# First guess of a norm's inverse root: ScalarE's exp(-ln(v)/2) in place of VectorE's reciprocal of a square root

## What was changed

ScalarE computes exp(-0.5 ln v) by two activations, and VectorE's reciprocal goes; the Newton step stays. ScalarE's table sets are loaded by explicit instructions: one set that holds both functions at the start and after each gate's Ln, and the plain logarithm's set ahead of each gate's Ln. The compiler places no load of its own any more.

```diff
-        def deviation(norm):
+        def first_guess(norm):
             i = ORDER[norm]
             act.wait_ge(var_done, i + 1)
-            nc.scalar.activation(dev[:, i % 2, :], var[:, i % 2, :], ACT.Sqrt).then_inc(dev_done, 1)
+            nc.scalar.activation(dev[:, i % 2, :], var[:, i % 2, :], ACT.Ln).then_inc(log_done, 1)
+            act.wait_ge(log_done, i + 1)
+            nc.scalar.activation(dev[:, i % 2, :], dev[:, i % 2, :], ACT.Exp, scale=-0.5).then_inc(guess_done, 1)
...
             for k, (dst, src, func, scale, add) in enumerate(steps):
+                if func == ACT.Ln:
+                    act.preload_act_table_set("natural_log")
                 op = nc.scalar.activation(dst[rows, :], src, func, scale=scale, bias=add)
...
+            act.preload_act_table_set("natural_log_exp_and_others")
+
+        act.preload_act_table_set("natural_log_exp_and_others")
         for i in range(2 * KC):
...
         def inverse(norm, out):
 
             i = ORDER[norm]
-            dve.wait_ge(dev_done, i + 1)
-            v = var[:, i % 2, :]
-            link(nc.vector.reciprocal(root[:, :], dev[:, i % 2, :]))
-            link(nc.vector.tensor_tensor(rough[:, :], root[:, :], root[:, :], ALU.mult))
+            dve.wait_ge(guess_done, i + 1)
+            v, guess = var[:, i % 2, :], dev[:, i % 2, :]
+            link(nc.vector.tensor_tensor(rough[:, :], guess, guess, ALU.mult))
             link(nc.vector.tensor_tensor(rough[:, :], rough[:, :], v, ALU.mult))
             link(nc.vector.tensor_scalar(rough[:, :], rough[:, :], -0.5, 1.5, ALU.mult, ALU.add))
-            link(nc.vector.tensor_tensor(out, root[:, :], rough[:, :], ALU.mult))
+            link(nc.vector.tensor_tensor(out, guess, rough[:, :], ALU.mult))
...
             act.wait_ge(dev_in, t + 1)
-            nc.scalar.activation(small[:, DEV2, t:t + 1], small[:, VAR2, t:t + 1], ACT.Sqrt).then_inc(dev_done, 1)
+            guess = small[:, GUESS2, t:t + 1]
+            nc.scalar.activation(guess, small[:, VAR2, t:t + 1], ACT.Ln).then_inc(log_done, 1)
+            act.wait_ge(log_done, t + 1)
+            nc.scalar.activation(guess, guess, ACT.Exp, scale=-0.5).then_inc(guess_done, 1)
...
         def last_inverse(t):
-            var, dev, r, a = (small[:, k, t:t + 1] for k in (VAR2, DEV2, ROOT2, ROUGH2))
-            dve.wait_ge(dev_done, t + 1)
-            link(nc.vector.reciprocal(r, dev))
-            link(nc.vector.tensor_tensor(a, r, r, ALU.mult))
+            var, guess, r, a = (small[:, k, t:t + 1] for k in (VAR2, GUESS2, ROOT2, ROUGH2))
+            dve.wait_ge(guess_done, t + 1)
+            link(nc.vector.tensor_tensor(a, guess, guess, ALU.mult))
             link(nc.vector.tensor_tensor(a, a, var, ALU.mult))
             link(nc.vector.tensor_scalar(a, a, -0.5, 1.5, ALU.mult, ALU.add))
-            nc.vector.tensor_tensor(r, r, a, ALU.mult).then_inc(root_done, 1)
+            nc.vector.tensor_tensor(r, guess, a, ALU.mult).then_inc(root_done, 1)
```

More of the change, by code:

```diff
@@ L172, in project @@
     steps = sb("steps", [P, 4, BT])
-    root, rough, kr_a, kr_b = (steps[:, i, :] for i in range(4))
+    rough, kr_a, kr_b = (steps[:, i, :] for i in range(1, 4))
     lat_raw, lat_sq = sb("lat_raw", [P, 2, BT]), sb("lat_sq", [P, 2, BT])
@@ L201, in project @@
     sums_done, lat_sums_done, q_sums_done = sem("sums_done"), sem("lat_sums_done"), sem("q_sums_done")
-    var_done, dev_done = sem("var_done"), sem("dev_done")
+    var_done, log_done, guess_done = sem("var_done"), sem("log_done"), sem("guess_done")
     rstd_t_done, lm_read, k_read, v_read, q_read = (sem("rstd_t_done"), sem("lm_read"), sem("k_read"),
@@ L455, in _ @@
             if i == KC + 2:
-                deviation(("x", 0))
-        deviation(("x", 1))
+                first_guess(("x", 0))
+        first_guess(("x", 1))
         for q in range(QTR):
@@ L470, in _ @@
                 nc.scalar.activation(ql_sq[:, :, :], ql_raw[:, :, :], ACT.Square).then_inc(q_lat_squared, 1)
-            deviation(("x", n))
+            first_guess(("x", n))
             latent_square(n)
@@ L476, in _ @@
             if n == 2:
-                deviation(("lat", 1))
-                deviation(("q", 0))
+                first_guess(("lat", 1))
+                first_guess(("q", 0))
             read_values(n, 0)
             if n + 1 == LAST:
-                deviation(("x", LAST))
-            deviation(("lat", n))
+                first_guess(("x", LAST))
+            first_guess(("lat", n))
             if n + 1 == LAST:
@@ L488, in _ @@
         high_keys(LAST, 0)
-        deviation(("lat", LAST))
+        first_guess(("lat", LAST))
         high_keys(LAST, 1)
@@ L1727, in finish @@
                                                  sem("h_ready"))
-    summed, factor_done, y_done, final_in, dev_in, dev_done = (
-        sem("summed"), sem("factor_done"), sem("y_done"), sem("final_in"), sem("dev_in"), sem("dev_done"))
+    summed, factor_done, y_done, final_in, dev_in, log_done, guess_done = (
+        sem("summed"), sem("factor_done"), sem("y_done"), sem("final_in"), sem("dev_in"), sem("log_done"),
+        sem("guess_done"))
     scaled, dve_step, stored = sem("scaled"), sem("dve_step"), sem("stored")
     gained, root_done, act_scaled = sem("gained"), sem("root_done"), sem("act_scaled")
-    SUM, MEAN, FACTOR, REST2, VAR2, DEV2, ROOT2, ROUGH2 = range(8)
+    SUM, MEAN, FACTOR, REST2, VAR2, GUESS2, ROOT2, ROUGH2 = range(8)
     A, B, C = range(FT - 3, FT)
```

## What the kernel has to compute

```python
def _rmsnorm(x, g):
    xf = x.astype(jnp.float32)
    y = xf * lax.rsqrt(jnp.mean(xf * xf, axis=-1, keepdims=True) + EPS)
    return (y * g.astype(jnp.float32)).astype(x.dtype)

h = _rmsnorm(x, g_mix)
p = h @ w_in                      # q, k, v, f_logit, q_lat, kv_lat, k_rope
log_f = jax.nn.log_sigmoid(f_logit + b_f)
cq  = _rmsnorm(q_lat, g_q) @ w_q_up
ckv = _rmsnorm(kv_lat, g_kv) @ w_kv_up
x = x + attention(...) @ w_o
x = x + square(relu(_rmsnorm(x, g_mlp) @ w_ff1)) @ w_ff2
return _rmsnorm(x, g_final)
```

## Baseline

| what | value |
|---|---|
| time, 3 runs | 691.2, 692.35, 692.36 us; median 692.35 |
| profiled execution | span 690.5 us on cores 6 and 7, the slowest; 682.9 us on core 2; 686.4 to 687.4 us on the others |
| busy | PE 96%, DVE 72%, ACT 47%, POOL 14% |
| square root, L408 | 18 x 418 ns, and 8 table loads of 1283 ns |
| gates, L444 | 16 table loads of 1283 ns |
| reciprocal, L540 | 18 x 1752 ns |
| longest TensorE waits before 290 us | 10.0 us for the first weights, then 5.9 us in two waits for `p_wk_lo` of L514 (the longer 3.6 us) |

### Its profile

How to read it: one execution, slowest core, us unless ns; L and a number is a source line. 1 busy time by engine, 2 the same in 40 slices (tenths; PEclk the granted TensorE clock), 3 DMA queues, 4 the chain that set the end, 5 groups by cost and what they waited for, 6 DMA issues and landing times.

```text
span 690.5 us, 10904 instructions; the slowest of 8 cores (682.9 to 690.5 us)
## 1 busy us (share of the span) xinstructions
PE 660.9 (96%) x4230; PEld 577.4 (84%) x4230; DVE 495.3 (72%) x842; ACT 323.1 (47%) x509; POOL 95.3 (14%) x73
## 2 busy tenths in 40 slices
PE   4879999999999999999999999999999999999995
PEld 4878989989899898688888876768788889999993
DVE  5587989999897888566776587859766555555544
ACT  5653443744644464553344243432475444444443
POOL 2222412224214105230000011000000000000001
PEclk9999999999999999899999999999999999999998
DMA  7772623325323317645544041203547655555521
GB/s 189 212 213 84 198 66 90 99 62 146 108 63 97 124 47 159 152 97 133 113 93 109 16 153 28 95 1 93 182 126 228 210 194 189 183 183 183 184 91 61
DMA packets 71091, 87.25 MB, mean 126 GB/s; under 512 B 37368, under 2 KB 55608, under 8 KB 70392
## 3 DMA queue, kind: packets, MB, share of 16 engines
q1 hardware_dynamic: 71041, 86.57, 43.1%
HBM read 72.79 MB, written 13.80 MB: 125 GB/s over the span
## 4 chain that ended last, share of the span: by engine, by line
PE 87%; DVE 6%; DMA 4%; ACT 2%; issue 0%; SPq 0%; DVEq 0%; ACTq 0%
PE psum L236 30%; PE psum L1970 29%; PE psum L1633 5%; PE psum L1647 5%; PE psum L1358 5%; PE psum L1326 2%; DMA p_raw_rest<-w_kv 2%; PE psum L1328 2%; PE psum L1281 2%; PE psum L1273 2%; DMA p_raw_rest<-w_q 2%; PE psum L1282 2%; PE psum L734 1%; PE psum L729 1%; DVE f_part_max L1202 1%; DVE p_wk_lo L514 1%
## 5 line engine op out<-in xcount | busy, mean ns | idle before, releaser
L236 PE MATMUL psum<-k_work_hi,p_wk_hi 128*128 128x256 f32 (+1 forms) x384 | 111.2, 290 | 6.4 <-DVE p_wk_lo L514 5.9
L236 PE MATMUL psum<-k_work_hi,p_wk_lo 128*128 128x256 f32 (+1 forms) x384 | 108.2, 282 | 0.0
L236 PE MATMUL psum<-k_work_lo,p_wk_hi 128*128 128x256 f32 (+1 forms) x384 | 108.1, 281 | 0.0
L1853 DVE TENSOR_TENSOR c_w_lo<-k_w_raw,c_w_hi 128x1024 fp32r<-128x1024 f32 x48 | 58.5, 1222 | 31.0 <-ACT c_w_hi L1771 31.0
L236 PEld LDWEIGHTS psum<-k_work_hi,p_wk_hi 128*128 128x128 f32 (+1 forms) x384 | 69.7, 182 | 8.7 <-DVE p_wk_lo L514 7.3
L236 PEld LDWEIGHTS psum<-k_work_lo,p_wk_hi 128*128 128x128 f32 (+1 forms) x384 | 69.6, 181 | 0.5
L236 PEld LDWEIGHTS psum<-k_work_hi,p_wk_lo 128*128 128x128 f32 (+1 forms) x384 | 69.8, 182 | 0.0
L236 PE MATMUL psum<-k_value_hi,k_work_hi 128*128 128x512 f32 x128 | 51.4, 402 | 0.0
L236 PE MATMUL psum<-k_value_hi,k_work_lo 128*128 128x512 f32 x128 | 50.7, 396 | 0.0
L1771 ACT ACTIVATE c_w_hi<-k_w_raw 128x1024 fp32r<-128x1024 f32 x48 | 49.1, 1047 | 1.6 <-DVE k_work_raw L1566 1.1
L1970 PE MATMUL psum<-k_work_hi,c_w_hi 128*128 128x256 f32 x176 | 49.3, 280 | 0.5 <-DVE k_work_lo L1858 0.5
(11 more groups left out here) (268 smaller groups left out, 1888.8 us busy)
## 6 DMA issues: line engine op xcount, KB each, us to landing
k_w_raw<-w_ff SPq DMA_DIRECT2D x64, 512.0 KB, 4.6
k_work_raw<-x_t SPq DMA_DIRECT2D x32, 256.0 KB, 4.0
feat<-k_latt SPq DMA_DIRECT2D x32, 256.0 KB, 2.9
v_dram<-p_raw_rest SPq DMA_DIRECT2D x16, 256.0 KB, 3.3
k_w_raw<-w_o SPq DMA_DIRECT2D x8, 512.0 KB, 4.9
p_raw_rest<-w_kv SPq DMA_DIRECT2D x5, 612.0 KB, 5.9
p_wk_hi<-feat SPq DMA_DIRECT2D x4, 512.0 KB
p_wk_lo<-feat SPq DMA_DIRECT2D x4, 512.0 KB, 7.2
```

Of the source, the lines that this page charges most:

```text
L236: op = nc.tensor.matmul(out, w[i], a[j], start=start and k == 0, stop=stop and k == 2, skip_group_check=shared)
L1853: nc.vector.tensor_tensor(w_lo[i % RING], raw[:, i % RAW, :], w_hi[i % RING].bitcast(F32), ALU.subtract).then_inc(w_ready, 1)
```

## On the chip

The kernel needs nearly the same time, 0.48% less.

The ratio of the changed kernel to the kernel before is 0.9952, with a 95% interval of 0.9931 to 0.9972: 3.3 us less of 690.7 us (median of the runs before beside it, 690.74 us). Runs in which one half of the chip ran at a lower clock are left out on both sides. The profiled execution took 688.64 us with a span of 686.7 us, against 690.5 us before.

A forecast was written before the change was run, and what follows sets the result against it. TensorE was taken as the bound between the weight split (28 to 67 us) and the last norm (from 678 us). Terms 1.7 + 1.4 + 0.2 + 0.3 = 3.6 us took 692.35 to 688.8 us, range 687.3 to 691.0 us.

The forecast's parts named there:

- TensorE starts 1.7 us sooner: First norm, slowest core: without VectorE's 1.67 us reciprocal, TensorE's idle stretch before the weight remainder shrinks from 3.6 to about 1.9 us.
- The shorter stall leaves the clock up, 1.2 to 1.6 us: 42 matmuls after the first norm's stall: 7.46 us on the slowest core, 5.90 on core 2; clock expected to stay up.
- The second norm adds at most 0.4 us: Its reciprocal (57 to 59 us) runs beside TensorE work, itself the bound until 66.4 us; 0.2 us in the sum.
- The other 16 reciprocals, the dropped table loads and the added exponentials are off the path: Between weight split and last norm: TensorE is the bound, so none of these count while ScalarE stays half idle.
- The end, 0.3 us: Last norm: two 0.15 us reciprocals with 0.04 us hand-over and a table load (some 0.2 us) go; exponential gives part back.
- The cores that kept their clock, 4 us ahead, don't become the slowest: Whole kernel: cores that kept their clock gain only 2 us, yet the 4 us lead keeps them from being slowest.
- The strongest way to a slower kernel: Seven projection blocks wait 0.42 us each for the second activation, 2.9 us; front gains only 0.5 us: 694.8 us; slower 0.06.

## Afterwards

### Why the prediction was right in size, and which steps were not

The forecast was 688.8 us from 692.35, 3.6 us less; measured were 3.3 us less. The largest part of the gain comes from one reciprocal, that of the first norm, which left VectorE ahead of the weight remainder that TensorE waits for, together with the lower clock that this wait brings. The profiled executions show it in the stretch from the first matmul with key weights to the second block's sum over partitions, here called the first stretch. It took 21.13 us before and 19.15 us after, mean of the eight cores. With that one reciprocal put back into the changed kernel it took 20.82 us; with it alone left out of the kernel before, 18.78 us.

Over whole runs its share is smaller than over that stretch. The span, mean of the cores over all counted runs, was 686.6 us before and 683.5 us after (standard errors 0.1 and 0.25 us). With the first norm's reciprocal put back it was 684.8 us, and with that reciprocal alone left out of the kernel before 685.3 us: 1.3 us either way, of 3.1 us. The second norm gives about 0.8 us and the end 0.4 us, by the stretches of the profiled executions; the remaining 0.6 us is assigned to nothing by these runs. Putting back the other 17 reciprocals gave 685.5 us, but about 1 us of that is a wait that neither the kernel before nor the changed one has (below).

That the sum came out is partly luck. For the first stretch 3.1 us were forecast and 1.98 measured in the mean of the cores, for the second norm 0.2 and 0.81, for the end 0.3 and 0.39: together 3.2 us, by terms that missed in opposite directions.

- **TensorE starts 1.7 us sooner: right on the slowest core, for another reason, and wrong on most.** This is the term that was mis-sized. The reciprocal of 1.75 us ran beside an add on GpSimd that had started 0.45 us before it. Without the reciprocal, the first multiply behind it, which reads its two operands from SBUF, stands there instead. On six cores it takes 1.52 us, not 0.42 us, until 0.3 us after the add's end; on two cores it starts just ahead of the add, and the next multiply takes 1.40 us. With GpSimd's add held back the first multiply took 0.42 us on all cores, and TensorE's matmul followed the inverse's start by 3.98 us. So the way from the start of the inverse to TensorE's matmul fell from 5.77 to 5.08 us, 0.7 us, on most cores. On cores 6 and 7, the slowest before, it fell from 6.8 to 4.96 and 5.08 us, since there a later add (45.07 to 46.46 us on core 7) had also held a weight remainder, 1.96 us and not 0.95, and after the change no longer met it. The prediction took the remainder's 1.9 us and the multiply's duration as fixed; that the two shifts added up to 1.7 us was chance. The Trainium skill, SBUF — State Buffer, section "SBUF: two separate sides", says that GpSimd and a VectorE operation with two SBUF inputs take one shared pair of ports by an exclusive lock, and that the later one is blocked to the end. The traces here agree: 1.52 us beside the add, 0.42 us without it, and no delay of the one-input reciprocal (1.75 us either way).
- **The shorter stall leaves the clock up, 1.2 to 1.6 us: the mechanism and its size held, its place did not.** With the stall of the kernel before filled by 24 matmuls whose result nothing reads, the clock stayed up on all eight cores, and the price is 1.6 us: the 42 matmuls behind the stall take 5.7 us and not 7.3. The span, mean of the cores over all counted runs, fell by it from 686.7 to 685.4 us. With the first norm's reciprocal in, 11 of 16 cores fell to the lower clock there; without it 3 of 24 did. But the forecast put the term on the slowest core, and there it failed: core 7 waited 1.9 us, just as forecast, and its 42 matmuls took 7.46 us again, with 0.54 of the clock granted. Core 0, the other slow one, lost its clock earlier, when its first key weights came late (0.50 from 31.35 to 38.18 us).
- **The second norm adds at most 0.4 us: too small.** The stretch from the second block's sum to the third's fell by 0.7 us on the slowest cores and 0.8 us in the mean (23.88 to 23.07). Without its reciprocal this norm's Newton steps run ahead of GpSimd's next adds and no longer beside them, so the inverse took 1.7 us and not 6.2 to 6.8; TensorE had been the bound for the rest of that time. TensorE's wait there is shown as 0.4 us, but that counts from the modelled end of the last matmul (0.40 us long), while matmuls without a wait start 0.23 us apart. With the reciprocals of all norms but the first put back the stretch took 24.07 us, 1.0 us more than the changed kernel's: with the first norm's wait cut, TensorE comes sooner and waits longer for the second.
- **The other 16 reciprocals, the dropped table loads and the added exponentials are off the path: right.** The 202 us from the third block's sum to the projection's end took 201.79 us on all cores, before and after. The room is small at one place: the added exponential together with the reciprocals put back made TensorE wait 0.7 us once, and this part took 202.74 us. The square-root table load ahead of the first norm is worth nothing measurable: with it kept and the first norm's reciprocal left out, the first stretch took 18.78 us, and in the changed kernel, without the load, 19.15 us. Its price itself: the Trainium skill, ScalarE: Activation LUTs, section "What ACT_TABLE_LOAD costs", gives some 1283 ns for the load and about as much again for a drain. The trace agrees with the first (1283 ns) and not with the second: the square root started 1.29 us after its load did, and the load 0.02 us after the operation before it.
- **The end, 0.3 us: right in its sum,** 0.39 us (5.30 to 4.91 us from the last matmul to the last scaling). The two tiny reciprocals with their hand-overs are all of it, 0.19 us each; the 0.2 us for the table load and the part given back by the exponential are not there, since VectorE did not wait for ScalarE in either kernel.
- **The cores that kept their clock, 4 us ahead, don't become the slowest: the premise was misread, and it is not so by core number.** Being 4 us behind was not the price of a lost clock alone: before, cores 0, 1 and 3 lost theirs at the same place (42 matmuls in 7.3 us) and were still 3 to 4 us ahead (686.4 to 687.4 us). Core 6 was behind for the held weight remainder (1.0 us) and for 10.2 us at half the clock from 286 us on; core 7 for the held remainder and because its key weights came late (first matmul with them at 31.8 us, 28.6 to 30.5 us elsewhere). Which core is slowest changes from execution to execution: in the two profiled ones it was cores 6 and 7, then 0 and 7, and core 6 was the fastest after (679.2 us), and its clock had not fallen anywhere ahead of TensorE's last matmul.

The strongest way to a slower kernel, a wait of seven blocks for the second activation, did not occur: 0.0 us in the 202 us where it would stand.

What stays open: why core 7 of the changed kernel lost its clock after a wait of 1.9 us while core 4 of the kernel before kept it after 2.5 us, and why the clock is at half for 3.4 to 13.7 us later on, from 279 us or from 493 us, on 41 of 56 profiled cores and not on the others. No run here varied either.

### What to carry to other kernels

An operation that leaves an engine is worth the shift of what stands behind it, not its own duration: look at what the other engines do in the slot into which the next operation moves, GpSimd above all where that next operation reads two operands from SBUF. The shift can work for you as well: in the first norm 1.75 us removed gave 0.7 us, and in the second VectorE's steps moved out of GpSimd's adds, and the inverse took 1.7 us in place of 6.2. Of eighteen long operations only the two that stood ahead of a TensorE wait counted, and a wait of TensorE costs more than its length if the clock falls behind it. Where data arrive by DMA, compare the mean of all cores stretch by stretch, since the slowest core's own trace mixes the change with its luck.

### What the runs showed of the hardware

- A multiply of two [128, 256] operands from SBUF: 0.42 us alone, 1.52 us if GpSimd's add of [128, 512] started 0.45 us before it. A weight remainder of [128, 712], with two SBUF operands also: 0.95 us alone, 1.96 us beside such an add. The reciprocal, with one: 1.75 us either way. But one operand is no guarantee: the Newton step's multiply-add of one [128, 256] operand took 0.29 us alone and 1.42 us when an add had started 0.03 us before it.
- TensorE's clock fell to the level of 1.2 GHz behind idle stretches of 1.8 to 3.6 us on some cores and not on others, and stayed there for 3.4 us. In the kernel before it fell on the cores that waited 2.2, 2.6, 2.5, 3.6 and 3.6 us and not on those with 1.6, 2.5 and 2.0 us; in the changed kernel after 1.9 us. The length of the wait alone does not decide it.
- The same instructions from the projection's end to the output took 404.5 us on some cores and 408 to 410 us on others, within one kernel and between kernels. The granted clock tells them apart: it stayed at 1.00 until TensorE's last matmul on the first, and on the slow ones it was 0.50 for 10.2 to 13.7 us, from 280 to 286 us on, just behind the hand-over from projection to attention. That spread is larger than the effect studied here.
